# Forget bias of the attention scores as one broadcast row per head instead of three matmuls

## The edit

Once, in the stage `project`, three small matmuls with `log_f` (8 heads) as weights put the cumulated log f of all heads into 8 rows of a PSUM bank; ScalarE copies them negated into `thin_rows`, and GpSimd's queue stores them to `cum_rows` in DRAM (8 KB). For each head a DMA then broadcasts one row of 256 numbers to 128 partitions (`behind_row`), and GpSimd adds it to the causal mask (`fox_bias`, 128x384, two buffers). VectorE adds `fox_bias` to the scores where it added `causal`. The score matmuls with `masked_log_f`, that tile and the constant `behind` go.

```diff
-            def mask_log_f(head):
-                if head >= 2:
-                    pool.wait_ge(fox_scored, head - 1)
-                m = masked_log_f[:, head % 2, :, :]
-                for n, (mask, t) in enumerate(((up_to, 0), (ones, 0), (up_to, 1))):
-                    nc.gpsimd.tensor_scalar(m[:, n, :], mask[:], log_f[:, t, head:head + 1], None, ALU.mult)\
-                        .then_inc(fox_masked, 1)
+            def load_behind(head):
+                if head >= 2:
+                    pool.wait_ge(fox_biased, head - 1)
+                pool.dma_start(behind_row[:, head % 2, :], cum_rows[head:head + 1, :].to_broadcast([P, TOK]))\
+                    .then_inc(behind_full[head % 2], 16)
+
+            def bias_scores(head):
+                pool.wait_ge(behind_full[head % 2], 16 * (head // 2 + 1))
+                if head >= 2:
+                    pool.wait_ge(fox_max, head - 1)
+                row, to = behind_row[:, head % 2, :], fox_bias[:, head % 2, :]
+                nc.gpsimd.tensor_tensor(to[:, 0:P], causal[:, 0:P], row[:, 0:P], ALU.add)
+                nc.gpsimd.tensor_tensor(to[:, P:3 * P], causal[:, P:3 * P], row[:, :], ALU.add).then_inc(fox_biased, 1)
...
-            pool.wait_ge(log_f_done, 1)
-            mask_log_f(0)
-            mask_log_f(1)
+            pool.wait_ge(cum_copied, 1)
+            pool.dma_start(cum_rows, thin_rows[0:HEADS, :]).then_inc(cum_stored, 16)
+            pool.wait_ge(cum_stored, 16)
+            load_behind(0)
+            load_behind(1)
+            bias_scores(0)
+            load_behind(2)
+            bias_scores(1)
+            load_behind(3)
             for g in range(1, 8):
...
                     load_bias(g + 1)
-                    mask_log_f(g + 1)
+                    bias_scores(g + 1)
+                if g + 3 < 8:
+                    load_behind(g + 3)
...
             project_out(start, 2, 36)
             splits(start, 4, 8)
+            act.wait_ge(cum_mult, 1)
+            nc.scalar.activation(thin_rows[0:HEADS, :], fox_bank[0][0:HEADS, 0:TOK], ACT.Copy, scale=-1.0).then_inc(cum_copied, 1)
 
             act.wait_ge(decay_mult, 1)
...
             def fox_mask_max(head):
                 dve.wait_ge(fox_scored, head + 1)
-                after_own(nc.vector.tensor_tensor(probs[:], fox_bank[1][:, 0:3 * P], causal[:], ALU.add))
+                dve.wait_ge(fox_biased, head + 1)
+                after_own(nc.vector.tensor_tensor(probs[:], fox_bank[1][:, 0:3 * P], fox_bias[:, head % 2, :], ALU.add))
...
             last.then_inc(decay_mult, 1)
+            pe.wait_ge(consts, 1)
+            pe.wait_ge(log_f_done, 1)
+            sums = fox_bank[0][0:HEADS, :]
+            nc.tensor.matmul(sums[:, 0:P], log_f[:, 0, :], up_to[:], start=True, stop=True)
+            nc.tensor.matmul(sums[:, P:TOK], log_f[:, 0, :], ones[:], start=True, stop=False)
+            nc.tensor.matmul(sums[:, P:TOK], log_f[:, 1, :], up_to[:], start=False, stop=True).then_inc(cum_mult, 1)
             blocks(start, 0, *x_of, 4, 8, 8)
...
                 pe.wait_ge(fox_qk, head + 1)
-                pe.wait_ge(fox_masked, 3 * head + 3)
                 if head > 0:
                     pe.wait_ge(fox_y_lo, head)
-                m = masked_log_f[:, head % 2, :, :]
                 s0, s1 = fox_bank[1][:, 0:P], fox_bank[1][:, P:3 * P]
-                nc.tensor.matmul(s0, qk_t[:, 0:P], qk_t[:, TOK:TOK + P], start=True, stop=False)
-                nc.tensor.matmul(s0, m[:, 0, :], behind[:, 0, 0:P], start=False, stop=True)
-                nc.tensor.matmul(s1, qk_t[:, P:TOK], qk_t[:, TOK:], start=True, stop=False)
-                nc.tensor.matmul(fox_bank[1][:, P:2 * P], m[:, 1, :], behind[:, 0, 0:P], start=False, stop=False)
-                nc.tensor.matmul(s1, m[:, 2, :], behind[:, 1, :], start=False, stop=True).then_inc(fox_scored, 1)
+                nc.tensor.matmul(s0, qk_t[:, 0:P], qk_t[:, TOK:TOK + P], start=True, stop=True)
+                nc.tensor.matmul(s1, qk_t[:, P:TOK], qk_t[:, TOK:], start=True, stop=True).then_inc(fox_scored, 1)
```

More of the change, by code:

```diff
@@ L95, in build @@
           w_merge_gate, b_merge_gate, w_out, ffn2_norm, ffn2_w_gate, ffn2_w_up, ffn2_w_down,
-          ple_norm, w_ple_proj, w_ple_gate, final_norm, out):
+          ple_norm, w_ple_proj, w_ple_gate, final_norm, cum_rows, out):
     BLOCK, GROUP, TURN, END = starts()
@@ L134, in build @@
         ones = sb("ones", [P, P])
-        behind = sb("behind", [P, TT, TOK])
         causal = sb("causal", [P, 3 * P])
@@ L150, in build @@
         qk_t = sb("qk_t", [P, 2 * TOK])
-        masked_log_f = sb("masked_log_f", [P, 2, 3, P])
+        behind_row = sb("behind_row", [P, 2, TOK])
+        fox_bias = sb("fox_bias", [P, 2, 3 * P])
         probs = sb("probs", [P, 3 * P])
@@ L205, in build @@
         bias_full = [sem("bias_full0"), sem("bias_full1")]
-        fox_turned, fox_qk, fox_masked, fox_scored = (sem(n) for n in ("fox_turned", "fox_qk", "fox_masked", "fox_scored"))
+        fox_turned, fox_qk, fox_biased, fox_scored = (sem(n) for n in ("fox_turned", "fox_qk", "fox_biased", "fox_scored"))
+        cum_mult, cum_copied, cum_stored = sem("cum_mult"), sem("cum_copied"), sem("cum_stored")
+        behind_full = [sem("behind_full0"), sem("behind_full1")]
         fox_max, fox_exp, fox_probs, fox_probs_turned = (sem(n) for n in ("fox_max", "fox_exp", "fox_probs", "fox_probs_turned"))
@@ L329, in _ @@
             nc.gpsimd.memset(later_in_chunk[:], 1.0).then_inc(pool_chain, 1)
-            nc.gpsimd.memset(behind[:], 1.0).then_inc(pool_chain, 1)
             nc.gpsimd.memset(causal[:], 0.0).then_inc(pool_chain, 1)
@@ L333, in _ @@
             nc.gpsimd.memset(down_t, 1.0).then_inc(pool_chain, 1)
-            pool.wait_ge(pool_chain, 9)
+            pool.wait_ge(pool_chain, 8)
             select(up_to[:], [[1, P]], 0, -1, 0.0)
             select(later_in_chunk[:], [[-1, P]], -1, 1, 0.0)
-            select(behind[:], [[P, TT], [-1, TOK]], -1, 1, 0.0)
             select(causal[:, 0:P], [[-1, P]], 0, 1, NEG)
@@ L341, in _ @@
             select(in_chunk[:, 1:2], [[0, 1]], -CHUNK, 1, 0.0)
-            pool.wait_ge(pool_chain, 16)
+            pool.wait_ge(pool_chain, 14)
             nc.gpsimd.affine_select(out=later_in_chunk[:, 0:CHUNK], in_=later_in_chunk[:, 0:CHUNK], pattern=[[0, CHUNK]],
@@ L1383, in _ @@
             blocks(start, 2, *x_of, 0, 2, 8)
-            pe.wait_ge(consts, 1)
             pe.wait_ge(log_a_done, 1)
+            pe.wait_ge(cum_copied, 1)
             for t in range(TT):
@@ L1605 @@
         args.append(nc.dram_tensor(f"in_{name}", a.shape, mybir.dt.from_np(a.dtype), kind="ExternalInput").ap())
+    args.append(nc.dram_tensor("cum_rows", (HEADS, TOK), F32, kind="Internal").ap())
     args.append(nc.dram_tensor("out_0", (1, TOK, D), F32, kind="ExternalOutput").ap())
```

## What the kernel has to compute

```python
f_cum = jnp.cumsum(log_f.astype(jnp.float32), axis=1).transpose(0, 2, 1)
logits = jnp.einsum('bqhd,bkhd->bhqk', q_i, k).astype(jnp.float32) * scale
logits = logits + fq_i[..., :, None] - f_cum[:, :, None, :]
logits = jnp.where(causal, logits, -jnp.inf)
probs = jax.nn.softmax(logits, axis=-1).astype(v.dtype)
```

## Baseline

| | |
|---|---|
| time, median of 3 runs (lowest to highest) | 2263.81 us (2263.66 to 2264.63) |
| profiled execution, span | 2264.0 us |
| PE (TensorE matmul) busy | 2246.8 us, 99% |
| DVE (VectorE) busy | 1162.5 us, 51% |
| ACT (ScalarE) busy | 1041.4 us, 46% |
| POOL (GpSimd) busy | 49.0 us, 2% |
| HBM | 418.91 MB read, 2.10 MB written, 186 GB/s |
| chain of work that ended last | PE 99% |

### Profiler output for the unedited kernel

One profiled execution on the slowest core, in us unless ns is written; L12 is line 12 of the kernel. 1 busy time (PEld: TensorE's weight loads), 2 busy tenths in 40 slices (PEclk: granted clock), 3 DMA queues, 4 the chain that ended last, 5 costly groups with the idle time before them and its releaser, 6 DMA issues.

```text
span 2264.0 us, 27758 instructions
## 1 busy us (share of the span) xinstructions
PE 2246.8 (99%) x10120; PEld 1852.5 (82%) x10120; DVE 1162.5 (51%) x1224; ACT 1041.4 (46%) x1259; POOL 49.0 (2%) x76
## 2 busy tenths in 40 slices
PE   8999999999999999999999999999999999999998
PEld 7888888888888888878777888888888888888886
DVE  5545444455555544445555665555554454545555
ACT  6455443444444444464444545545443344444454
POOL 2000000000000000000110000000000000000000
PEclk9999999999999999999999999999999999999999
DMA  7666666666666666655554555666666666666564
GB/s 232 191 186 192 187 191 193 193 190 190 187 187 187 202 194 191 181 169 161 164 162 157 183 187 185 188 190 189 187 191 192 192 194 186 191 188 209 186 190 145
DMA packets 314703, 422.18 MB, mean 186 GB/s; under 512 B 18862, under 2 KB 201200, under 8 KB 314496
## 3 DMA queue, kind: packets, MB, share of 16 engines
q1 hardware_dynamic: 313408, 417.41, 60.0%
q0 software_dynamic: 1184, 3.67, 0.5%
q10 hardware_dynamic: 32, 0.01, 0.0%
HBM read 418.91 MB, written 2.10 MB: 186 GB/s over the span
## 4 chain that ended last, share of the span: by engine, by line
PE 99%; ACT 0%; issue 0%; DMA 0%; DVE 0%; SPq 0%; ACTq 0%; POOLq 0%; POOL 0%
PE acc L1226 32%; PE acc L1228 31%; PE acc L1227 31%; PE turn L1246 2%; PE turn L1458 0%; PE turn L1471 0%; DMA raw<-in_ffn_w_up 0%; PE fox L1406 0%; PE fox L1421 0%; PE fox L1419 0%; PE fox L1432 0%; PE fox L1228 0%; PE fox L1227 0%; PE fox L1226 0%; PE fox L1426 0%
## 5 line engine op out<-in xcount | busy, mean ns | idle before, releaser
L826 DVE TENSOR_TENSOR w_lo<-raw,w_hi 128x1024 fp32r<-128x1024 f32 x788 | 965.0, 1226 | 1049.7 <-ACT w_hi L426 1048.8
L426 ACT ACTIVATE w_hi<-raw 128x1024 fp32r<-128x1024 f32 x788 | 835.1, 1060 | 1190.5 <-PE acc L1228 1176.7
L1226 PE MATMUL acc<-w_hi,x_hi 128*128 128x512 f32 x1584 | 624.8, 394 | 0.9 <-DVE w_lo L826 0.9
L1228 PE MATMUL acc<-w_hi,x_lo 128*128 128x512 f32 x1584 | 618.4, 390 | 0.0
L1227 PE MATMUL acc<-w_lo,x_hi 128*128 128x512 f32 x1584 | 617.6, 390 | 0.0
L1226 PEld LDWEIGHTS acc<-w_hi,x_hi 128*128 128x128 f32 x1584 | 298.0, 188 | 67.7 <-issue 4.8
L1228 PEld LDWEIGHTS acc<-w_hi,x_lo 128*128 128x128 f32 x1584 | 297.9, 188 | 63.2
L1227 PEld LDWEIGHTS acc<-w_lo,x_hi 128*128 128x128 f32 x1584 | 298.2, 188 | 60.2
L1226 PE MATMUL acc<-w_hi,slab_r 128*128 128x512 f32 x832 | 325.2, 391 | 0.0
L1228 PE MATMUL acc<-w_hi,slab_r 128*128 128x512 f32 x832 | 323.9, 389 | 0.0
L1227 PE MATMUL acc<-w_lo,slab_r 128*128 128x512 f32 x832 | 323.7, 389 | 0.0
(11 more groups left out here) (199 smaller groups left out, 689.2 us busy)
## 6 DMA issues: line engine op xcount, KB each, us to landing
raw<-in_ffn_w_gate SPq DMA_DIRECT2D x352, 256.0 KB
raw<-in_ffn_w_up SPq DMA_DIRECT2D x352, 256.0 KB
raw<-in_ffn_w_down SPq DMA_DIRECT2D x176, 512.0 KB
raw<-in_w_in SPq DMA_DIRECT2D x96, 512.0 KB
raw<-in_w_merge_gate SPq DMA_DIRECT2D x64, 512.0 KB
raw<-in_w_out SPq DMA_DIRECT2D x32, 512.0 KB
raw<-in_w_ple_gate SPq DMA_DIRECT2D x32, 512.0 KB
raw<-in_w_branch_fox SPq DMA_DIRECT2D x16, 512.0 KB
```

What stands on the lines that cost most here:

```text
L426: nc.scalar.activation(w_hi[:, slot, :, :], raw[:, slot, :, :], ACT.Copy).then_inc(hi_split, 1)
L826: nc.vector.tensor_tensor(w_lo[:, slot, :, :], raw[:, slot, :, :], w_hi[:, slot, :, :].bitcast(F32), ALU.subtract).then_inc(lo_split, 1)
L1226: nc.tensor.matmul(to, hi(kt)[:, tok], w_hi[:, slot, k, :], start=kt == 0, stop=False)
L1228: last = nc.tensor.matmul(to, lo(kt)[:, tok], w_hi[:, slot, k, :], start=False, stop=kt == BK * nb - 1)
```

## Forecast, written ahead of the run

The prediction took TensorE to bound the kernel without a gap, busy 225.00 of 225.00 us in the merge stage. Its sum was 2263.8 - 6.96 + 0.76 = 2257.6 us, range 2256.0 to 2259.6.

## Measured

Run time stayed within half a per cent, down by 0.3%.

The changed kernel takes 2257.66 us (median of 6 runs, 2256.83 to 2258.56), the kernel before 2264.22 us (6 runs, 2263.65 to 2265.24): a ratio of 0.997, 95% interval 0.996 to 0.9979, so it is faster by 6.56 us.

A forecast was written before the change was run, and what follows sets the result against it.

The forecast's parts named there:

- What a matmul costs is the distance between starts: Head scores on TensorE: three matmuls removed save the time to the next start, 0.87 us a head, 6.96 us for eight.
- What comes in once: TensorE, once: three small matmuls of the sums at 0.66 us, plus 0.1 us for changing over.
- The way through DRAM stays hidden: From log f (970.8 us) to first scores (1029.20): some 58 us for matmuls, copy, store, load and two additions.
- The slow case: Late biases hold VectorE, w_lo falls behind, TensorE starves 2.7 us in each head: 2279 us; chance of slower 0.03.
- Equal work on VectorE: VectorE's addition to the scores keeps its size; on GpSimd two additions replace three multiplications of about 0.6 us each.

## Looking back

### Why the prediction was right

The prediction was 2257.6 us, and 2257.66 us was measured. The main cause of the gain is the three float32 matmuls taken out of each head's scores, on a TensorE that had no gap there: they were worth 7.2 us of TensorE's stream, of which the new small matmuls take back 0.8. That the forecast is met to 0.06 us is luck: the runs of the changed kernel alone range from 2256.83 to 2258.56 us. The gain itself was forecast at 6.2 us net and measured at 6.56.

- *What a matmul costs is the distance between starts.* The forecast read 0.22, 0.22 and 0.43 us from the starts of the old score group, 0.87 us a head and 6.96 us for eight. In the profiles, the first to the last score group came 6.2 us closer together over seven heads, and the rest from the last group on became 1.0 us shorter: 7.2 us. Two runs isolate the matmuls as the cause. With the three matmuls alone left out of the old kernel, and its GpSimd work kept, it took 2256.79 us against 2264.62 us. With three matmuls of the same sizes and zero weights put back into the new kernel, it took 2265.01 us: the whole gain was gone. By the listed durations of the three (275, 274 and 380 ns for each of two records) the forecast would have been 1.86 us a head and 14.9 us in all, twice too much. The Trainium skill says in "Perfetto Trace Analysis", section "Identifying the Most-Contended Engine", that the busy share of matmuls is not a good measure of how close a kernel is to the limit, because pipelined instructions look smaller in the trace. In this trace they look larger, 1.86 us listed against 0.87 us of stream, and the measurement decides: the listed durations are a poor price here too, but they err upward.
- *What comes in once.* The forecast put 0.76 us on the three small matmuls of the sums; they hold the stream for 0.75 us (982.37 to 983.12), and the stretch from the thin projection to the first scores grew by 0.8 us in every profile with them.
- *The way through DRAM stays hidden.* The forecast counted 58 us from log f to the first scores. Some 23 us of these go by before the bias is complete, for which the forecast gave no figure: log f is ready at 969.2 us, the sums stand behind other work in TensorE's order and end at 983 us, and the bias is complete at 992.5 us. VectorE uses it 39 us later. The slow case, biases that come late and starve TensorE, did not happen: no wait of TensorE for it is in the trace. Even with the additions held back until a head's scores were done, the kernel took 2257.74 us, because VectorE's order still held other work when the bias became ready: in the first head until 1032.09 us, with the bias ready at 1032.01.
- *Equal work on VectorE.* This step was incomplete. The forecast said that VectorE's addition keeps its size, and it does (550 ns before, 550 ns after, medians). What the forecast left out is VectorE's other work: for six of the heads GpSimd's new additions hold up a w_lo of VectorE by 1.0 us each, and VectorE's busy time rises from 1162.5 to 1168.0 us. It costs nothing here, since TensorE never waits for those blocks; with the additions held back, VectorE is busy for 1161.9 us, and the time stays the same.
- *What the sum leaves out.* The two profiled executions differ by 7.9 us, 1.5 us more than the 6.4 us that the stretches of the change explain. Those 1.5 us lie in the first 43 us of the kernel, far ahead of the change. Over the profiles of all six kernels the stretch up to the thin projection took 956.1 to 958.7 us, the longest and the shortest of them with GpSimd's old work in place; with the constant that the change dropped built again at the start, it took 956.5 us. So nothing ties it to the change. What differs there is when the first large matmul starts and how long the large matmuls start 0.43 instead of 0.23 us apart; what sets these two was not isolated.

### What to carry to other kernels

Where one engine runs without a gap, price a removed or added instruction by the distance from its start to the next start in the trace, not by its duration, and look at what follows it: the last matmul of a group can cost more or less because of its new neighbour. Work that moved to an idle engine and through DRAM cost the bound engine nothing here, because its result was ready before the slot in which the consumer's own order would use it; read that slot from the consumer's timeline, and look at what the moved work slows down beside it. To compare two profiles, cut them at marks that both have, so that spread in untouched stretches isn't booked to the change.

### What the runs showed of the hardware beside that

GpSimd and VectorE shut each other out where their instructions fall together. In the kernel before, GpSimd's multiplication came 0.05 us after a w_lo of VectorE and took 1.64 us instead of 0.59; after the change, GpSimd's addition comes 0.03 us ahead of a w_lo, and the w_lo takes 2.22 us instead of 1.23. The rows of before (POOL, DVE), then of after:

```profile
1052.06 1.64 POOL L376 TENSOR_SCALAR masked_log_f<-up_to,log_f 128x128 f32<-128x128 f32 x1
1053.69 0.59 POOL L376 TENSOR_SCALAR masked_log_f<-ones,log_f 128x128 f32<-128x128 f32 x1
```
```profile
1052.01 1.23 DVE L826 TENSOR_TENSOR w_lo<-raw,w_hi 128x1024 fp32r<-128x1024 f32 x1 [0.55 <-ACT w_hi L426]
```
```profile
1050.41 0.47 POOL L362 TENSOR_TENSOR fox_bias<-causal,behind_row 128x128 f32<-128x128 f32 x1
1050.82 0.74 POOL L363 TENSOR_TENSOR fox_bias<-causal,behind_row 128x256 f32<-128x256 f32 x1
```
```profile
1050.44 2.22 DVE L822 TENSOR_TENSOR w_lo<-raw,w_hi 128x1024 fp32r<-128x1024 f32 x1 [0.56 <-ACT w_hi L420]
```

With the additions held back until after the scores, it is GpSimd's turn to lose: the addition of 256 columns then takes 1.77 us instead of 0.74 beside a w_lo that keeps its 1.23 us. Which of the two is held up shows in the recorded starts only where these lie far enough apart. Before the change GpSimd starts 0.04 to 0.08 us behind the w_lo in six heads and is held up in all of them. After it, GpSimd starts 0.03 to 0.04 us ahead in three heads and the w_lo is held up; but so it is in three others, where GpSimd's record starts 0.01 to 0.03 us behind. With the additions held back, 0.03 to 0.05 us behind, GpSimd is held up in all eight. The Trainium skill states in "SBUF — State Buffer", section "Who interferes with whom", that a VectorE instruction with two inputs in SBUF contends with a GpSimd instruction that reads SBUF, and that the order of issue decides which of them blocks. The traces agree that they contend, at some 1.0 us on either side. They agree on the order where GpSimd starts ahead, or 0.04 us and more behind; at 0.01 to 0.03 us behind the recorded starts don't settle it.
